# A decoder layer's feed-forward rebuilt as seven 512-column products per column pair

## The edit

The 1024 prompt rows become two blocks of 512 columns (row tiles 0 to 3 and 4 to 7), and gate and up are computed by seven products with 512 columns for each block of 2 x 128 weight columns, in place of eight (Strassen, in Winograd's form). There are 22 such column pairs, 11 of gate and 11 of up. The row blocks' sums S1 to S4 are made once per row tile by VectorE and GpSimd and split into hi and lo; the weight sums T1 to T4 are made for each pair by GpSimd. VectorE combines the products from four PSUM banks. The first two products of the first four pairs (P1, P2) need only row tiles 0 to 3 and come first. A fourth row tile is normalised and transposed in the last stage of cross-attention.

The 32 sample rows are no longer columns beside the others: they are the stationary operand of plain float32 matmuls in 32-column tiles, whose four partial rows a matmul with a stacked identity adds.

The hidden values are written to DRAM and read back in two halves of 512 rows for the down projection, whose weights are loaded and split twice. The row tiles, too, are kept in DRAM until the end. Weight units are half as large (4 slices of 128) and wait in a ring of four; the loops are written out. The last four tiles (before: three) are finished behind the last matmul.

```diff
--- before.py
+++ after.py
@@ -1889,10 +1889,10 @@
...
-                 (7, 1): [("ahead", 0)], (7, 3): [("ahead", 1)]})
...
+                 (6, 0): [("prea", "f", 3)], (7, 1): [("ahead", 0)], (7, 2): [("preb", "f", 3)], (7, 3): [("ahead", 1)]})
...
+                cols = slice(P * t, P * t + P)
+                dve.wait_ge(S["ophi_done"], ready(part_of("f0", t)))
+                dve.tensor_tensor(F["A_lo"][:, :, cols], pair[2][:].rearrange("p (k n) -> p k n", k=KT),
+                                  F["A_hi"][:, :, cols].bitcast(F32), ALU.subtract).then_inc(S["oplo_done"], 1)
...
+PRODUCTS = ("P1", "P6", "P2", "P7", "P5", "P4", "P3")
+FORM_OF = dict(P1="A11", P6="S2", P2="A12", P7="S3", P5="S1", P4="A22", P3="S4")
+FORM_ORDER = ("A22", "S1", "S3", "S2", "S4")
+PAIRS = FT
+EARLY = 4
+RING = 4
+SEQUENCE = [(p, q) for p in range(EARLY) for q in ("P1", "P2")]
+SEQUENCE += [(p, q) for p in range(PAIRS) for q in PRODUCTS if p >= EARLY or q not in ("P1", "P2")]
+AT = {pq: n for n, pq in enumerate(SEQUENCE)}
+NG = len(SEQUENCE)
+UNIT_K = (4, 4, 4, 4, 3, 3)
+UNIT_K0 = (0, 4, 8, 12, 16, 19)
+NU = 2 * KT * 6
+POSTS = (0, 1, 2, 3, 8, 4, 5, 6, 7)
...
+HEAD = {
+    0: (("weight", 2), ("weight", 3), ("post", 6), ("post", 7), ("norm", 4)),
+    1: (("weight", 4),),
+    2: (("post", 8), ("weight", 5), ("norm", 6)),
+    3: (("turn", 4), ("weight", 6), ("norm", 5), ("form", 4)),
+    4: (("turn", 6), ("weight", 7), ("norm", 8)),
+    5: (("turn", 5), ("form", 6), ("norm", 7)),
+    6: (("form", 5), ("turn", 8)),
+    7: (("turn", 7), ("form", 7), ("weight", 8), ("weight", 9), ("weight", 10)),
+}
...
+        places = dict(S2=(PAN, PAN + 8 * D), S3=(PAN + 16 * D, PAN + 24 * D), S1=(PAN + 32 * D, PAN + 40 * D), A22=(0, 8 * D), S4=(16 * D, XF))
+        form = {n: tuple(at(n + e, [P, 4, 512], o, F32R) for e, o in zip(("hi", "lo"), two)) for n, two in places.items()}
...
+        acc = dict(P1=0, P2=0, P6=1, P7=1, P5=2, P3=2, P4=3)
...
+            def store_hidden(i):
+                after(sp, "am1", i)
+                after(sp, "am3", i)
+                sp.dma_start(F["a_rows"][i], sg[i % 2][:]).then_inc(a_stored[i % 2], 16)
...
+            def load_held(h, i):
+                x = PAIRS // 2 * h + i
+                after(sp, "alo_done", x - 3)
+                sp.wait_ge(a_stored[i % 2], 16 * (i // 2 + 1))
+                sp.dma_start(held[:, x % 3], F["a_rows"][i].rearrange("p (e h) n -> p h e n", h=2)[:, h]).then_inc(held_full[x % 3], 16)
...
+            def form_pool(t):
+                i = form_at(t)
+                x = F["xT"](t - 4)
+                after(pool, "fs_done", 2 * i)
+                after(pool, "flo_done", 5 * i - 2)
+                pool.tensor_tensor(s_at["S2"][:], s_at["S1"][:], x[:, 0:4], ALU.subtract).then_inc(S["fp_done"], 1)
+                after(pool, "fp_done", 2 * i)
+                after(pool, "flo_done", 5 * i - 1)
+                if i == 0:
+                    after(pool, "postT", 2)
+                pool.tensor_tensor(s_at["S4"][:], x[:, 4:8], s_at["S2"][:], ALU.subtract).then_inc(S["fp_done"], 1)
...
+            def combine(n):
+
+                p, q = SEQUENCE[n]
+                w = raw[p % 2]
+                b11, b12, b21, b22 = w[:, 0:4, 0:P], w[:, 0:4, P:2 * P], w[:, 4:8, 0:P], w[:, 4:8, P:2 * P]
+                if p and q in ("P6", "P7", "P4"):
+                    after(pool, "lo_done", AT[p - 1, dict(P6="P5", P7="P7", P4="P4")[q]])
+                if q == "P6":
+                    after(pool, "t_done", 4 * p - 1)
+                    pool.wait_ge(raw_full[p % 2], 16 * (p // 2 + 1))
+                    if p == 0:
+                        after(pool, "turnT", 4)
+                    pool.tensor_tensor(tw["T1"][:], b12, b11, ALU.subtract).then_inc(S["t_done"], 1)
+                    after(pool, "t_done", 4 * p)
+                    pool.tensor_tensor(tw["T2"][:], b22, tw["T1"][:], ALU.subtract).then_inc(S["t_done"], 1)
+                elif q == "P7":
+                    pool.tensor_tensor(tw["T3"][:], b22, b12, ALU.subtract).then_inc(S["t_done"], 1)
+                elif q == "P4":
+                    after(pool, "t_done", 4 * p + 1)
+                    pool.tensor_tensor(tw["T4"][:], tw["T2"][:], b21, ALU.subtract).then_inc(S["t_done"], 1)
...
+            def weight(n):
+
+                p, q = SEQUENCE[n]
+                if q in ("P1", "P2"):
+                    k = slice(0, 4) if q == "P1" else slice(4, 8)
+                    if p < EARLY:
+                        act.wait_ge(first_full[p % 2], 16 * (p // 2 + 1))
+                        src = first(p)[:, k]
+                    else:
+                        act.wait_ge(raw_full[p % 2], 16 * (p // 2 + 1))
+                        src = raw[p % 2][:, k, 0:P]
+                elif q == "P3":
+                    src = raw[p % 2][:, 4:8, P:2 * P]
+                else:
+                    after(act, "t_done", 4 * p + dict(P5=0, P6=1, P7=2, P4=3)[q])
+                    src = tw[dict(P5="T1", P6="T2", P7="T3", P4="T4")[q]][:]
+                after(act, "prod_done", n - RING)
+                act.activation(ring_hi[:, n % RING], src, ACT.Copy).then_inc(S["hi_done"], 1)
...
+            def split(h, i):
+                x = PAIRS // 2 * h + i
+                (a, b), k = held_at(i)
+                after(dve, "ahi_done", x)
+                dve.tensor_tensor(b[:, k], held[:, x % 3], a[:, k].bitcast(F32), ALU.subtract).then_inc(S["alo_done"], 1)
...
+            def form_lo(t):
+                i, cols = form_at(t), slice(P * (t - 4), P * (t - 4) + P)
+                a21 = pair[place_of("turn", t)][:, 0:512].rearrange("p (k n) -> p k n", k=4)
+                after(dve, "turn_a", i)
+                after(dve, "fp_done", 2 * i - 2)
+                after(dve, "flo_done", 5 * i - 3)
+                dve.tensor_tensor(s_at["S1"][:], a21, a22[:, i % 2], ALU.add).then_inc(S["fs_done"], 1)
+                dve.tensor_tensor(s_at["S3"][:], F["xT"](t - 4)[:, 0:4], a21, ALU.subtract).then_inc(S["fs_done"], 1)
+                for m, n in enumerate(FORM_ORDER):
+                    after(dve, "fhi_done", 5 * i + m)
+                    src = a22[:, i % 2] if n == "A22" else s_at[n][:]
+                    dve.tensor_tensor(form[n][1][:, :, cols], src, form[n][0][:, :, cols].bitcast(F32), ALU.subtract).then_inc(S["flo_done"], 1)
...
+            def out(n):
+
+                p, q = SEQUENCE[n]
+                i = p // 2
+                to = (lambda b: sg[i % 2][:, b]) if is_gate(p) else (lambda b: uc[:, b - 1])
+                if q == "P6":
+                    after(dve, "prod_done", n)
+                    after(dve, "t1_done", p)
+                    after(dve, "out_done", 5 * p - 1)
+                    dve.tensor_tensor(u2[:], t1_of(p)[:], bank[1][:], ALU.add).then_inc(S["out_done"], 1)
+                elif q == "P7":
+                    after(dve, "prod_done", n)
+                    dve.tensor_tensor(u3[:], t1_of(p)[:], bank[1][:], ALU.add).then_inc(S["out_done"], 1)
+                elif q == "P5":
+                    if is_gate(p) and i > 1:
+                        dve.wait_ge(a_stored[i % 2], 16 * (i // 2))
+                    if not is_gate(p):
+                        after(dve, "am3", i - 1)
+                    after(dve, "prod_done", n)
+                    after(dve, "out_done", 5 * p + 1)
+                    dve.tensor_tensor(to(3), u3[:], bank[2][:], ALU.add).then_inc(S["out_done"], 1)
+                elif q == "P4":
+                    after(dve, "prod_done", n)
+                    dve.tensor_tensor(to(1), u3[:], bank[3][:], ALU.subtract).then_inc(S["out_done"], 1)
+                elif q == "P3":
+                    after(dve, "prod_done", n)
+                    dve.tensor_tensor(to(2), u2[:], bank[2][:], ALU.add).then_inc(S["out_done"], 1)
+                    if not is_gate(p):
+                        after(dve, "silu3", i)
+                        after(dve, "out_done", 5 * p + 4)
+                        dve.tensor_tensor(sg[i % 2][:, 1:4], sg[i % 2][:, 1:4], uc[:], ALU.mult).then_inc(S["am3"], 1)
+                if not is_gate(p) and q == ("P6" if p < EARLY else "P2"):
+                    after(dve, "silu1", i)
+                    if p < EARLY:
+                        after(dve, "first_done", p - 1)
+                    else:
+                        after(dve, "prod_done", n)
+                    dve.tensor_tensor(sg[i % 2][:, 0], sg[i % 2][:, 0], (early[p] if p < EARLY else bank[0])[:], ALU.mult).then_inc(S["am1"], 1)
...
+            def product(n):
+
+                p, q = SEQUENCE[n]
+                early_one = p < EARLY and q in ("P1", "P2")
+                b = p if early_one else acc[q]
+                if q == "P1" and p >= EARLY:
+                    after(pe, "silu1", (p - 1) // 2)
+                    after(pe, "am1", (p - 2) // 2)
+                elif q == "P2":
+                    after(pe, "t1_done", p)
+                elif q == "P6":
```

(264 more changed lines are left out.)

601 lines of the change are left out of this document (325 added, 276 removed).

## The program it belongs to

```python
mix = jnp.concatenate([y_ssd, y_att.astype(x.dtype)], axis=-1) @ p['w_out']
x = x + rmsnorm(mix, p['g_mix_post'])
c = cross_attend(rmsnorm(x, p['g_x_pre']), mem_k, mem_v, p['w_xq'], p['w_xo'])
x = x + rmsnorm(c, p['g_x_post'])
hf = rmsnorm(x, p['g_ffn_pre'])
f = (jax.nn.silu(hf @ p['w_gate']) * (hf @ p['w_up'])) @ p['w_down']
x = x + rmsnorm(f, p['g_ffn_post'])
```

## The kernel as it stood

| | |
|---|---|
| time, median of 3 (lowest to highest) | 1712.2 us (1711.99 to 1714.44) |
| span of the profiled execution | 1711.1 us |
| TensorE busy | 1634.2 us (96%) |
| VectorE busy | 908.0 us (53%) |
| ScalarE busy | 749.9 us (44%) |
| GpSimd busy | 240.6 us (14%) |
| mean granted TensorE clock | 0.986 |

### Its profile

One profiled execution on the slowest core, in us unless ns is written; L12 is line 12 of the kernel. 1 busy time (PEld: TensorE's weight loads), 2 busy tenths in 40 slices (PEclk: granted clock), 3 DMA queues, 4 the chain that ended last, 5 costly groups with the idle time before them and its releaser, 6 DMA issues. The chain is left out here.

```text
span 1711.1 us, 27754 instructions
## 1 busy us (share of the span) xinstructions
PE 1634.2 (96%) x10741; PEld 1552.2 (91%) x10741; DVE 908.0 (53%) x1161; ACT 749.9 (44%) x1355; POOL 240.6 (14%) x319
## 2 busy tenths in 40 slices
PE   7999999998989989999999999999999999999996
PEld 7988888887769989999788999999999999999996
DVE  3578879986545755334454444433544443455533
ACT  4556656765334544333353333332333333344432
POOL 2013325433101111222310000000000000000000
PEclk9999999999989999999999999999999999999998
DMA  6533333334539444443536444543354443365651
GB/s 187 134 111 79 75 111 87 87 120 140 162 84 281 119 136 124 148 136 111 184 113 172 123 123 124 153 125 98 105 168 125 132 136 115 110 188 169 181 168 48
DMA packets 383827, 226.29 MB, mean 132 GB/s; under 512 B 34915, under 2 KB 373967, under 8 KB 383714
## 3 DMA queue, kind: packets, MB, share of 16 engines
q1 hardware_dynamic: 379122, 208.19, 42.4%
q0 software_dynamic: 4608, 16.78, 2.8%
HBM read 215.88 MB, written 10.07 MB: 132 GB/s over the span
## 5 line engine op out<-in xcount | busy, mean ns | idle before, releaser
L2740 DVE TENSOR_TENSOR ffn_lo<-ffn_raw,ffn_hi 128x1024 fp32r<-128x1024 f32 (+1 forms) x178 | 237.3, 1333 | 360.1 <-ACT ffn_hi L2668 360.1
L2807 PE MATMUL f_bank<-next_hi,ffn_hi 128*128 128x384 f32 (+1 forms) x1056 | 342.9, 325 | 10.1 <-DVE ffn_lo L2740 8.4
L2807 PE MATMUL f_bank<-next_lo,ffn_hi 128*128 128x384 f32 (+1 forms) x1056 | 342.2, 324 | 0.0
L2807 PE MATMUL f_bank<-next_hi,ffn_lo 128*128 128x384 f32 (+1 forms) x1056 | 342.1, 324 | 0.0
L2668 ACT ACTIVATE ffn_hi<-ffn_raw 128x1024 fp32r<-128x1024 f32 (+1 forms) x178 | 203.3, 1143 | 232.6 <-PE f_bank L2807 232.6
L2807 PEld LDWEIGHTS f_bank<-next_hi,ffn_hi 128*128 128x128 f32 x1056 | 199.7, 189 | 11.3 <-issue 9.2
L2807 PEld LDWEIGHTS f_bank<-next_hi,ffn_lo 128*128 128x128 f32 x1056 | 199.7, 189 | 0.0
L2807 PEld LDWEIGHTS f_bank<-next_lo,ffn_hi 128*128 128x128 f32 x1056 | 199.6, 189 | 0.0
L2807 PE MATMUL f_bank<-f_ahi,ffn_hi 128*128 128x384 f32 (+1 forms) x528 | 171.0, 324 | 0.2 <-DVE ffn_lo L2740 0.2
L2807 PE MATMUL f_bank<-f_ahi,ffn_lo 128*128 128x384 f32 (+1 forms) x528 | 170.4, 323 | 0.0
L2807 PE MATMUL f_bank<-f_alo,ffn_hi 128*128 128x384 f32 (+1 forms) x528 | 170.4, 323 | 0.0
(11 more groups left out here) (469 smaller groups left out, 3186.8 us busy)
## 6 DMA issues: line engine op xcount, KB each, us to landing
ffn_raw<-w_gate SPq DMA_DIRECT2D x66, 512.0 KB, 3.8
ffn_raw<-w_up SPq DMA_DIRECT2D x66, 512.0 KB, 3.9
ffn_raw<-w_down SPq DMA_DIRECT2D x48, 704.0 KB, 4.6
panel_raw<-w_in SPq DMA_DIRECT2D x108, 256.0 KB, 3.3
panel_raw<-w_xq SPq DMA_DIRECT2D x24, 512.0 KB, 3.9
panel_raw<-w_xo SPq DMA_DIRECT2D x24, 512.0 KB, 4.1
ffn_raw<-cache_mem_k POOLq DMA_DIRECT2D x16, 512.0 KB, 4.8
ffn_raw<-cache_mem_v POOLq DMA_DIRECT2D x16, 512.0 KB, 4.5
```

Source lines behind the costliest of these rows:

```text
L2740: dve.tensor_tensor(w_lo[:, s % 2, 0:kt], raw[:, s, 0:kt], w_hi[:, s % 2, 0:kt].bitcast(F32), ALU.subtract)\
L2807: ins = pe.matmul(out, a[:, s % 2, k, :], b[:, k0 + k, 0:w], start=(first and k == 0 and m == 0), stop=(last and k == kt - 1 and m == 2))
```

## A guess before measuring

TensorE was taken to set the time: matmuls 656 us, sample rows 27 and 12, transposes 14, then waits of 15, 10 and 6 made 740 us against 787; about 4 us lost elsewhere. Forecast 1669 us, from 1652 to 1694.

## Measured

New time over old: 1.0259, so slower.

| | before | after |
|---|---|---|
| time, median (lowest to highest) | 1713.3 us | 1758.1 us (1753.1 to 1764.0, 4 runs) |
| span of the profiled execution | 1711.1 us | 1751.4 us |
| ratio after / before | | 1.0259, 95% interval 1.0231 to 1.0287 |

The account below looks back on a forecast made before the run.

Parts of the forecast that it names:

- The saving by wider and fewer matmuls: Feed-forward on TensorE: 756 us of removed matmuls replaced by 2904 matmuls with 512 columns at 226 ns, 656 us.
- about 13 ns come on top whatever the width: TensorE matmuls: a fixed cost of about 13 ns beside the columns, so a 512-column matmul takes about 226 ns.
- The sample rows as matmuls of their own: Separate products for the 32 sample rows: about 27 us over 22 pairs and about 12 us in the down projection.
- The head: Start of the feed-forward, before S1 to S4 exist: TensorE has about 30 us of work, VectorE about 40; 15 us waiting.
- VectorE's splits were taken at 0.65 us whatever runs beside them: VectorE's work before S1 to S4 exist: about 0.65 us for a 128x512 half, taken as half of 1225 ns.
- The hidden values' way through DRAM: Hidden tiles through DRAM at the turn to the down projection and between its halves: 10 us of new waits.
- The rival that was named: In the 22 pairs, sums, splits and bank evictions hold TensorE over 2 us each, giving back 43 us; slower, chance 0.06.
- The end and the added tile ahead: Outside the feed-forward: the longer end and the tile added ahead of it cost about 4 us.

## Looking back

### Why the prediction was wrong

I forecast 1669 us, 44 us under the kernel before; it took 1758 us, 45 us over it. The main cause of the slowdown is that the rebuilt feed-forward makes TensorE wait at new places: beside the matmuls it now has 86 us of transposes, waiting and lower clock (72 us of it waiting and lower clock) where it had 31 us, 55 us more, and only 22 us had been won by the products; the end grew by 5 us as well. With the read-backs of the hidden values, the sums at the head and the late row-tile loads left out together, the kernel took 1696.0 us against 1716.1 us before: the ratio goes from 1.0259 to 0.9893, about 63 us (4.6 us of it behind the last matmul). Part of what was left out there is work that the result needs, so not all of it could be won back. The products themselves do pay, but little.

- **The saving by wider and fewer matmuls** (756 us before, 656 us forecast for 2904 matmuls at 226 ns). The count was right. The first step that failed was "about 13 ns come on top whatever the width": with 512 columns 21 ns came on top (234 ns a matmul), so the term is 680 us, 24 us more. The saving is 76 us, not 100. With 448 columns a matmul took 200.0 ns, so up to there the rule held within 1 ns; it was carried one step too far. Why the last 64 columns cost more stays open.
- **The sample rows as matmuls of their own** (39 us forecast). They cost 54 us by the trace, and without them the kernel took 1702.7 us, 55.4 us less: all of it on TensorE's path. The timeline that the price was read from shows two records for each float32 matmul, and its eight were four matmuls. So 22 us of the 76 are left.
- **The head**, until the second row block's operands are there (15 us of waiting forecast). TensorE was busy 35.9 of the first 55 us, and part of that at the lower clock; its eight products and eight groups of transposes are 31 us of work, so 24 us were lost. The place was right: without the sums S1 to S4 and their splits the kernel took 1740.7 us, 17.4 us less, and some 10 us of waiting were left over. The size was off at least in part because VectorE's splits were taken at 0.65 us whatever runs beside them. Timeline of VectorE, GpSimd and TensorE at the end of the head:

```profile
947.31 1.75 DVE L3080 TENSOR_TENSOR f_S1lo<-f_s,f_S1hi 128x512 fp32r<-128x512 f32 x1
948.98 0.68 DVE L3080 TENSOR_TENSOR f_S3lo<-f_s,f_S3hi 128x512 fp32r<-128x512 f32 x1
...
954.99 1.75 DVE L3080 TENSOR_TENSOR f_S3lo<-f_s,f_S3hi 128x512 fp32r<-128x512 f32 x1
```

```profile
954.48 1.71 POOL L2834 TENSOR_TENSOR f_T<-f_raw 128x512 f32<-128x512 f32 x1
```

```profile
961.89 0.76 PE L3196 MATMUL f_bank<-f_S2hi,ring_hi 128*128 128x512 f32 x1 [7.25 <-DVE ring_lo L3036]
962.45 0.63 PE L3196 MATMUL f_bank<-f_S2lo,ring_hi 128*128 128x512 f32 x1
962.88 0.63 PE L3196 MATMUL f_bank<-f_S2hi,ring_lo 128*128 128x512 f32 x1
```

  Where GpSimd makes its sums at the same time, such a split takes 1.4 to 1.8 us, else 0.68 us. With GpSimd's weight sums left out the last split of S3 took 0.68 us in place of 1.75 us:

```profile
958.10 0.68 DVE L3078 TENSOR_TENSOR f_S3lo<-f_s,f_S3hi 128x512 fp32r<-128x512 f32 x1
```

  TensorE's wait for a weight split then fell from 7.2 to 2.8 us, and the whole kernel was 7.0 us shorter, only just clear of the noise. And after the 7.2 us of waiting TensorE's matmuls start 0.43 us apart in place of 0.23 us, at the lower clock (1.2 GHz): the wait is paid a second time, and so are those below.
- **The hidden values' way through DRAM** (10 us forecast for the turn to the down projection and its middle). With all but three read-backs left out the kernel took 1731.1 us, 27.0 us less. Of the waits this is the term that was missed by most: the 10 us were put down without working out what stands behind a read-back. Loads of half a megabyte take about 5 us to land, there is room for three, and the splits that wait for them stand in ScalarE's and VectorE's order ahead of the evictions and weight splits that TensorE needs: 4.9 us before the last product of the last pair, 5.9 us within the first panel of w_down, 13.8 us in the middle, each with slower matmuls after it. At the 5.9 us the weight splits stood behind the split of the last hidden tile, which was stored at 1427.1 us, asked back at 1431.0 us and there at 1435.3 us. And in the middle SyncE issued a read 7.5 us after there was room for it, behind six loads of w_down.
- **Late row tiles** (no term of the sum). From 1605 to 1640 us VectorE's addition waits for a row tile from DRAM, and the next weight splits wait behind it:

```profile
1619.82 1.23 DVE L3138 TENSOR_TENSOR f_xrow<-f_xrow,f_scaled 128x1024 f32<-128x1024 f32 x1 [7.56 <-DMA f_xrow<-x_rows]
1620.96 1.15 DVE L3041 TENSOR_TENSOR ring_lo<-f_raw_d,ring_hi 128x512 fp32r<-128x512 f32 x2
```

  TensorE idled 6.3 us by it, and with the read-backs of the hidden values alone left out two such waits were still there (7.5 us). These loads made the end longer too: it takes 18.8 us without them and 23.4 us with them.
- **The rival that was named**, a ring of sums, splits and evictions that holds TensorE over 2 us in each pair, is not what happened. From 1000 to 1400 us TensorE was busy 398.4 of 400 us, and taking GpSimd's weight sums away gave nothing there (379.2 of 380 us busy, against 378.4). The time ended on that rival's side for another reason: the losses lie at the joints of the stages, not in the pairs.

The terms that were off add up: 24 us of matmuls, 15 us of sample rows and 41 us of waits (72 against 31) are 80 us, and the forecast span of the feed-forward of 740 us becomes the measured 820.5 us. The end and the added tile ahead cost 6.6 us where 4 were forecast, and the median lies 5 us above the profiled execution; that is the miss of 89 us.

### What to carry to other kernels

Where a change makes the main engine's work shorter by a tenth, price the joints between its stages as carefully as the work: follow, in each engine's program order, what stands ahead of the instruction that TensorE needs next, and whether that waits for a transfer. In this kernel that would have meant asking for the read-backs as soon as there is room, ahead of weights that can wait, and keeping evictions from standing behind their splits; no run here tries it. And take the price of a matmul from its own width and kind, counting records against the program's matmuls.

### What the runs showed of the hardware

- A float32r matmul took 12.4 to 13.3 ns beyond its columns at 2.4 GHz with 288, 384 and 448 columns, and 21.0 ns with 512. The Trainium skill, page "TensorE: Matmul & The Clock Gate", section "Back-to-back issue gap", gives columns / 2.4 GHz + 2.5 ns for an isolated matmul and about 131 ns at 512 columns for a sustained stream with weight loads; its section "Wait — 56ns, not 53.3ns?" gives 215.7 ns at 512 columns back to back. No row here agrees with any of them: in this stream of float32r matmuls, each with a weight load, it was 234.3 ns, and the measurement decides.
- VectorE's subtraction of two SBUF operands slowed beside GpSimd (886 against 691 ns on average in the pairs, up to 1.78 us at the head), its additions with one operand in PSUM did not (0.69 us in both). The Trainium skill, page "SBUF — State Buffer", section "Who interferes with whom", says that a VectorE instruction with two SBUF inputs contends with a GpSimd instruction that reads SBUF, and one with a single SBUF input does not; the trace agrees.
- The sample rows' matmuls, of plain float32 operands, stand in the trace as two records each (352 for 176); the float32 transposes stand as one.
